# Weights stored in DRAM in the order of the partitions, and embedding rows stored by channel

**Profile.** The page is one execution under the profiler, slowest core; times in us unless marked ns, Lnnn a source line. Parts: engine busy times, 40 slices in busy tenths (PEclk is TensorE's granted clock), DMA queues, the critical chain, the costliest instruction groups (busy, mean ns, idle before and its releaser), DMA issues.

```text
span 1523.6 us, 25580 instructions; the slowest of 8 cores (1485.9 to 1523.6 us)
## 1 busy us (share of the span) xinstructions
PE 1420.4 (93%) x8589; PEld 750.3 (49%) x8589; DVE 870.5 (57%) x1651; ACT 623.8 (41%) x1358; POOL 258.7 (17%) x288
## 2 busy tenths in 40 slices
PE   3799999987877989998999999999999999999997
PEld 2455555454443444555555555544554554554443
DVE  2544656555675557665534346536656656657676
ACT  2445555434765646666222225430121121221664
POOL 2400000001274444545100001100000000000011
PEclk9899999998987999999999999999999999999999
DMA  9692734988995051117946244799889994010122
GB/s 235 102 162 61 145 78 76 165 145 186 181 191 120 29 85 37 36 36 159 153 113 137 66 88 138 121 134 162 182 129 170 192 153 75 19 29 15 56 84 84
DMA packets 123232, 172.42 MB, mean 113 GB/s; under 512 B 28990, under 2 KB 94583, under 8 KB 122336
## 3 DMA queue, kind: packets, MB, share of 16 engines
q0 software_dynamic: 55200, 43.52, 23.0%
q1 hardware_dynamic: 66368, 83.28, 22.0%
q10 hardware_dynamic: 1536, 43.99, 12.6%
HBM read 184.95 MB, written 75.68 MB: 171 GB/s over the span
## 4 chain that ended last, share of the span: by engine, by line
PE 81%; DMA 7%; issue 3%; ACT 3%; DVE 3%; POOL 2%; SPq 1%; DVEq 0%; ACTq 0%; POOLq 0%
PE psum L682 73%; DMA wi<-w_in 2%; DMA vp<-kvst 2%; PE psum L806 1%; DMA ogx<-oscr 1%; SPq L232 1%; PE psum L941 1%; DMA xt<-x 1%; PE psum L952 1%; PE psum L908 1%; ACT pr L930 1%; DMA sts<-S_s 1%; DMA smk<-qscr 1%; ACT raw L1528 1%; PE psum L1781 0%
## 5 line engine op out<-in xcount | busy, mean ns | idle before, releaser
L682 PE MATMUL psum<-wm,rT 128*128 128x512 bf16 (+1 forms) x1088 | 239.9, 379 | 0.0
L682 PE MATMUL psum<-h2T,wm 128*128 128x411 bf16 (+1 forms) x1280 | 226.3, 339 | 4.2 <-issue 3.6
L1833 DVE TENSOR_TENSOR xb<-psum,xb 128x512 f32<-128x512 f32 (+1 forms) x272 | 187.5, 690 | 43.3 <-PE psum L682 31.0
L682 PE MATMUL psum<-wr,hT 128*128 128x512 bf16 x768 | 183.1, 389 | 8.8 <-DVE sm L1517 3.5
L682 PEld LDWEIGHTS psum<-h2T,wm 128*128 128x128 bf16 x1280 | 124.5, 98 | 103.1 <-issue 6.9
L1819 DVE TENSOR_TENSOR rT<-psum,rl 128x411 bf16<-128x411 f32 (+1 forms) x160 | 93.4, 586 | 137.1 <-ACT rl L1817 137.1
L682 PEld LDWEIGHTS psum<-wm,rT 128*128 128x128 bf16 (+1 forms) x1088 | 104.7, 97 | 128.5 <-issue 3.6
L682 PE MATMUL psum<-hT,wi 128*128 128x512 bf16 x640 | 153.3, 387 | 13.8 <-DMA wi<-w_in 11.5
L1817 ACT ACTIVATE rl<-psum 128x411 f32<-128x411 f32 (+1 forms) x160 | 81.8, 512 | 174.4 <-PE psum L682 174.4
L682 PE MATMUL psum<-hT,t1w 128*128 128x411 bf16 (+1 forms) x640 | 118.7, 337 | 1.6 <-ACT sg L1686 1.0
L682 PE MATMUL psum<-wi,hT 128*128 128x512 bf16 (+1 forms) x496 | 118.2, 387 | 1.3 <-DVE kvst L845 1.3
(11 more groups left out here) (204 smaller groups left out, 1946.3 us busy)
## 6 DMA issues: line engine op xcount, KB each, us to landing
ks<-ck ACTq DMA_DIRECT2D x16, 1023.5 KB, 17.4
vs<-cv ACTq DMA_DIRECT2D x16, 1023.5 KB, 26.3
oscr<-ogs SPq DMA_DIRECT2D x32, 256.0 KB, 4.2
wm<-w_up POOLq DMA_DIRECT2D x8, 1024.0 KB, 28.2
wm<-w_dn POOLq DMA_DIRECT2D x8, 1024.0 KB, 30.0
y<-xb SPq DMA_DIRECT2D x16, 512.0 KB, 2.7
kt<-rk SPq DMA_DIRECT2D x17, 432.0 KB, 3.2
xr<-x SPq DMA_DIRECT2D x14, 512.0 KB, 3.9
```

Of the source, the lines that this page charges most:

```text
L682: ins = e.matmul(out, lhsT=l, rhs=r, start=(i == 0), stop=(i == n - 1))
L1833: dve.op(lambda e, b=b, xv=xv, rows=rows: e.tensor_tensor(out=xv, in0=ps[0:rows, b, :], in1=xv, op=ALU.add), reads=[bank_t[b], x1_t[t]], w ...
```

**Old kernel.**

| what | value |
|---|---|
| time, median of 3 runs | 1514.76 us |
| the profiled execution: its time, and its span on the slowest core (core 2) | 1526.52 us, 1523.6 us |
| spans of the 8 cores in it | 1485.9 to 1523.6 us |
| mean granted TensorE clock of the cores | 0.975 to 0.988 |
| TensorE (PE) busy | 1420.4 us, 93% |
| VectorE (DVE), ScalarE (ACT), GpSimd (POOL) busy | 870.5, 623.8, 258.7 us |
| share of the chain that ended last: PE, DMA | 81%, 7% |

**Reference program.**

```python
h = rms_norm(x, ln1)
rq, rk, rv, rg, aq, ak, av, gr, ga = jnp.split(h @ w_in, split_idx, axis=-1)   # w_in (1024, 9728)
ret_out = ...   # retention, 8 heads, then GroupNorm and a swish gate
att_out = ...   # three dilated window attentions, combined by their softmax denominators
mixed = sigmoid(gr) * (ret_out @ w_rb) + sigmoid(ga) * (att_out @ w_ab)
x = x + mixed @ w_o
u = rms_norm(x, ln2) @ w_up                                # w_up (1024, 4096)
x = x + square(relu(u)) @ w_down                           # w_down (4096, 1024)
x = x + sigmoid(x @ w_ple_gate) * (ple @ w_ple)            # ple (2048, 256), w_ple (256, 1024)
y = rms_norm(x, lnf_g)
```

**Change tried.** Every weight is laid out in DRAM as the blocks that the kernel loads, each with 128 partitions and one run of 16 KB (4 KB for the 128-column blocks of the merge) in each partition. A whole load then names a plain two-dimensional block; before, it gathered 8 (or 4) pieces of a row for each partition: 2 KB pieces for 512 columns, 4 KB for 1024, 512 bytes for 128. The half loads at the start still take half of each piece, 1 KB. The embedding rows are laid out by channel, and one transfer brings them straight into pT, issued at the block of the MLP where w_ple is loaded; the 17 loads, 34 transposes and 17 copies go. In the last stage pT is waited for as one tile.

```diff
-    pp = din("pp", [S, 256])
-    psm = din("psm", [4, 256])
+    pp = din("pp", [128, 2 * NT])
-    w_in = din("w_in", [D, 9728])
+    w_in = din("w_in", [15, 128, 4096])
+    w_g = din("w_g", [2, 8, 128, 1024])
-    w_rb = din("w_rb", [D, D])
+    w_rb = din("w_rb", [8, 128, 1024])
-    w_up = din("w_up", [D, 4096])
-    w_dn = din("w_dn", [4096, D])
+    w_up = din("w_up", [8, 128, 4096])
+    w_dn = din("w_dn", [8, 128, 4096])
...
-        src = w_in[0:1024, col0:col0 + 512].rearrange("(k p) n -> p k n", p=128)
+        src = w_in[col0 // 512].rearrange("p (k n) -> p k n", k=8)
         if not halves:
-            pool.dma(vv, src, key, writes=t, after=state["x_in"])
+            pool.dma(v, w_in[col0 // 512], key, writes=t, after=state["x_in"])
             return vv, t
         pool.dma(vv[:, :, 0:256], src[:, :, 0:256], key + "a", writes=t[0:1], after=state.get("x_in", ()))
...
-        pool.dma(v, w_in[0:1024, 512 * j:512 * (j + 1)].rearrange("(k p) n -> p k n", p=128), "wr%d" % j, writes=[t], after=after)
+        pool.dma(v, w_in[j], "wr%d" % j, writes=[t], after=after)
...
-        sp.dma(rbv[i], w_rb[0:1024, 128 * f:128 * f + 128].rearrange("(k p) n -> p k n", p=128), "rbf%d" % i, writes=[rb_t[i]])
-        for wi, c0 in ((0, 7680), (1, 8704)):
-            pool.dma(t1v[s_][wi], w_in[0:1024, c0 + 128 * f:c0 + 128 * f + 128].rearrange("(k p) n -> p k n", p=128),
-                     "t1w%d_%d" % (s_, wi), writes=[t1_t[s_][wi]])
+        sp.dma(rb2[i], w_rb[f], "rbf%d" % i, writes=[rb_t[i]])
+        for wi in range(2):
+            pool.dma(t1f[s_][wi], w_g[wi, f], "t1w%d_%d" % (s_, wi), writes=[t1_t[s_][wi]])
...
-        pool.dma(v, src.rearrange("(k p) n -> p k n", p=128), "wm%d" % i, writes=[mlp_t[i]])
+        pool.dma(mlp_slots[i], src, "wm%d" % i, writes=[mlp_t[i]])
...
-    pT_t = P.tiles(["pT%d" % t for t in range(17)], OP, 4 * NT)
+    pT_t = P.tile("pT", OP, 4 * NT)
...
-    def ple_load(t):
-    def ple_in(t):
...
         if j == 1:
-            pool.dma(wpl, w_pl[:, :].rearrange("(k p) n -> p k n", p=128), "wpl", writes=[wpl_t])
-        if 2 <= j <= 7:
-            for t in range(3 * (j - 2), min(3 * (j - 1), 17)):
-                ple_in(t)
-        if 1 <= j <= 6:
-            for t in range(3 * (j - 1), min(3 * j, 17)):
-                ple_load(t)
+            pool.dma(wpl2, w_pl[:, :], "wpl", writes=[wpl_t])
+            pool.dma(pT2, pp[:, :], "pT", writes=[pT_t])
```

More of the change, by code:

```diff
@@ L480, in build_program @@
     cv = [din("cv%d" % g, [4, WINS[g], 512]) for g in range(3)]
-    pp = din("pp", [S, 256])
-    psm = din("psm", [4, 256])
+    pp = din("pp", [128, 2 * NT])
     ln1g = din("ln1g", [1, D])
-    w_in = din("w_in", [D, 9728])
+    w_in = din("w_in", [15, 128, 4096])
+    w_g = din("w_g", [2, 8, 128, 1024])
     gng = din("gng", [D])
-    w_rb = din("w_rb", [D, D])
-    w_ab = din("w_ab", [512, D])
-    w_o = din("w_o", [D, D])
+    w_rb = din("w_rb", [8, 128, 1024])
+    w_ab = din("w_ab", [128, 4096])
+    w_o = din("w_o", [2, 128, 4096])
     ln2g = din("ln2g", [1, D])
-    w_up = din("w_up", [D, 4096])
-    w_dn = din("w_dn", [4096, D])
-    w_pl = din("w_pl", [256, D])
-    w_pg = din("w_pg", [D, D])
+    w_up = din("w_up", [8, 128, 4096])
+    w_dn = din("w_dn", [8, 128, 4096])
+    w_pl = din("w_pl", [128, 2048])
+    w_pg = din("w_pg", [2, 128, 4096])
     relb = din("relb", [32, 12])
@@ L1248, in load_wr @@
         off = OW + 8192 * (0, 4, 1, 2, 3)[j] if j < 5 else OV1
-        v = view("wr%d" % j, off, 4096, BF16).rearrange("p (k n) -> p k n", k=8)
+        v = view("wr%d" % j, off, 4096, BF16)
         t = P.tile("wr%d" % j, off, 8192)
-        pool.dma(v, w_in[0:1024, 512 * j:512 * (j + 1)].rearrange("(k p) n -> p k n", p=128), "wr%d" % j, writes=[t], after=after)
-        wr[j] = (v, t)
+        pool.dma(v, w_in[j], "wr%d" % j, writes=[t], after=after)
+        wr[j] = (v.rearrange("p (k n) -> p k n", k=8), t)
     OR = END - 12352
@@ L1623, in build_program @@
     RBOFF = [OSS, OV0 + 12288]
-    wab = view("wab", END - 8192, 4096, BF16).rearrange("p (k n) -> p k n", k=4)
+    wab2 = view("wab", END - 8192, 4096, BF16)
+    wab = wab2.rearrange("p (k n) -> p k n", k=4)
     t1_t = [None, None, None]
-    rbv = [view("rbf%d" % i, RBOFF[i], 1024, F32).rearrange("p (k n) -> p k n", k=8) for i in range(2)]
+    rb2 = [view("rbf%d" % i, RBOFF[i], 1024, F32) for i in range(2)]
+    rbv = [v.rearrange("p (k n) -> p k n", k=8) for v in rb2]
     rb_t = [None, None]
@@ L1635, in load_t1 @@
             rb_t[i] = P.tile("rbf%d" % i, RBOFF[i], 4096)
-        sp.dma(rbv[i], w_rb[0:1024, 128 * f:128 * f + 128].rearrange("(k p) n -> p k n", p=128), "rbf%d" % i, writes=[rb_t[i]])
-        for wi, c0 in ((0, 7680), (1, 8704)):
-            pool.dma(t1v[s_][wi], w_in[0:1024, c0 + 128 * f:c0 + 128 * f + 128].rearrange("(k p) n -> p k n", p=128),
-                     "t1w%d_%d" % (s_, wi), writes=[t1_t[s_][wi]])
+        sp.dma(rb2[i], w_rb[f], "rbf%d" % i, writes=[rb_t[i]])
+        for wi in range(2):
+            pool.dma(t1f[s_][wi], w_g[wi, f], "t1w%d_%d" % (s_, wi), writes=[t1_t[s_][wi]])
         dve.op(lambda e: e.tensor_tensor(out=t1v[s_][2], in0=rbv[i], in1=gcol.unsqueeze(2).broadcast_to([128, 8, 128]), op=ALU.mult),
                reads=[rb_t[i], gcol_t], writes=[t1_t[s_][2]])
-    t1v = [[view("t1w%d_%d" % (s_, i), T1OFF[s_] + 2048 * i, 1024, BF16).rearrange("p (k n) -> p k n", k=8) for i in range(3)]
-           for s_ in range(3)]
+    t1f = [[view("t1w%d_%d" % (s_, i), T1OFF[s_] + 2048 * i, 1024, BF16) for i in range(3)] for s_ in range(3)]
+    t1v = [[v.rearrange("p (k n) -> p k n", k=8) for v in vs_] for vs_ in t1f]
     load_t1(0)
     wab_t = P.tile("wab", END - 8192, 8192)
-    pool.dma(wab, w_ab[:, :].rearrange("(k p) n -> p k n", p=128), "wab", writes=[wab_t])
+    pool.dma(wab2, w_ab[:, :], "wab", writes=[wab_t])
     mix_t = P.tiles(["mix%d" % b for b in range(5)], OW, 16 * NT)
@@ L1653, in build_program @@
     bring8 = Ring(list(range(8)))
-    wo = [view("wo%d" % i, OZ + 4160 + 8192 * i, 4096, BF16).rearrange("p (k n) -> p k n", k=8) for i in range(2)]
+    wo2 = [view("wo%d" % i, OZ + 4160 + 8192 * i, 4096, BF16) for i in range(2)]
+    wo = [v.rearrange("p (k n) -> p k n", k=8) for v in wo2]
     wo_t = [P.tile("wo%d" % i, OZ + 4160 + 8192 * i, 8192) for i in range(2)]
@@ L1666, in build_program @@
     for i in range(2):
-        pool.dma(wo[i], w_o[:, 512 * i:512 * (i + 1)].rearrange("(k p) n -> p k n", p=128), "wo%d" % i, writes=[wo_t[i]])
+        pool.dma(wo2[i], w_o[i], "wo%d" % i, writes=[wo_t[i]])
     for f in range(8):
@@ L1719, in build_program, with load_m @@
     mlp_n = [0]
-    def load_m(src):
+    def load_m(src, k=8):
         i = mlp_n[0] % 6
@@ L1725, in load_m @@
             mlp_t[i] = P.tile("wm%d" % i, OWM[i], 8192)
-        k = src.shape[0] // 128
-        v = mlp_slots[i].rearrange("p (k n) -> p k n", k=k)
-        pool.dma(v, src.rearrange("(k p) n -> p k n", p=128), "wm%d" % i, writes=[mlp_t[i]])
-        return v, mlp_t[i]
+        pool.dma(mlp_slots[i], src, "wm%d" % i, writes=[mlp_t[i]])
+        return mlp_slots[i].rearrange("p (k n) -> p k n", k=k), mlp_t[i]
     def load_up(j):
-        return load_m(w_up[:, 512 * j:512 * (j + 1)])
+        return load_m(w_up[j])
     def load_dn(j):
-        return load_m(w_dn[512 * j:512 * (j + 1), :])
+        return load_m(w_dn[j], 4)
     mw = {}
@@ L1795, in build_program @@
     OP = OZ + 20608
-    pT = view("pT", OP, 2 * NT, BF16).rearrange("p (k n) -> p k n", k=2)
-    pT_t = P.tiles(["pT%d" % t for t in range(17)], OP, 4 * NT)
-    wpl = view("wpl", OP + 8256, 2048, BF16).rearrange("p (k n) -> p k n", k=2)
+    pT2 = view("pT", OP, 2 * NT, BF16)
+    pT = pT2.rearrange("p (k n) -> p k n", k=2)
+    pT_t = P.tile("pT", OP, 4 * NT)
+    wpl2 = view("wpl", OP + 8256, 2048, BF16)
+    wpl = wpl2.rearrange("p (k n) -> p k n", k=2)
     wpl_t = P.tile("wpl", OP + 8256, 4096)
-    ppring, o = ringbuf("pp", OP + 8256 + 4096, 256, BF16, 4)
+    o = OP + 8256 + 4096
     assert o <= OSS
@@ L1834, in down @@
                    reads=[bank_t[b], x1_t[t]], writes=[x1_t[t]])
-    ple = {}
-    def ple_load(t):
-        rows = 128 if t < 16 else 4
-        p_, p_t, key = ple[t] = ppring.next()
-        pool.dma(p_[0:rows, :], pp[128 * t:128 * (t + 1), :] if t < 16 else psm[:, :], key, writes=[p_t])
-    def ple_in(t):
[L1844 to L1856, removed]
     for j in range(8):
@@ L1868, in build_program @@
         if j == 1:
-            pool.dma(wpl, w_pl[:, :].rearrange("(k p) n -> p k n", p=128), "wpl", writes=[wpl_t])
-        if 2 <= j <= 7:
-            for t in range(3 * (j - 2), min(3 * (j - 1), 17)):
-                ple_in(t)
-        if 1 <= j <= 6:
-            for t in range(3 * (j - 1), min(3 * j, 17)):
-                ple_load(t)
-    wpg = [load_m(w_pg[:, 512 * i:512 * (i + 1)]) for i in range(2)]
+            pool.dma(wpl2, w_pl[:, :], "wpl", writes=[wpl_t])
```

(23 more changed lines are left out.)

**Effect.** The kernel now needs 0.58% less time.

The changed kernel took 1501.11 us, the median of 13 runs; the kernel before, run beside it, 1512.7 us. The ratio is 0.9942, with a 95% interval of 0.9918 to 0.9965: faster by 0.6%, inside the forecast range and 7 us under the 1508 us that were forecast.

A forecast was written before the change was run, and what follows sets the result against it. TensorE was taken to bound the late part, and waits for transfers the first stage. From 1514.8 us, 2.6 for transposes and 4 for less contention were subtracted, giving 1508 us, range 1495 to 1520.

The forecast's parts named there:

- Transposes, forecast 2.6 us: In the MLP's chain on TensorE, six transposes cost 0.45 us, so removing all 34 saves 2.6 us.
- "In place of 17" loads: One embedding load replaces 17 and is needed only in the last stage, some 300 us after issue; no gain counted.
- Engine time of the weights' queue: DMA engine time of weight loads, 23.0% for 55,200 packets, falls by a third to a half, mostly off the path.
- "4 us" from less contention in the first 350 us: Early, loads of x and stores freeing staging buffers gain 4 us, less than half of the 11.5 us weight wait.
- The six half loads: At the kernel's opening, 1 KB pieces remain, so the first load's 24.8 us from issue to landing stays nearly unchanged.
- The way to the other side: Early, changed order and long packets delay x loads; two more 5.9 us waits give 1524 us; slower by over 0.5%: 0.13.

**Why the prediction was right.**

Forecast was 1508 us, 6.6 us less than before, in a range of 1495 to 1520; measured were 1501.1 us beside 1512.7, a ratio of 0.9942 (0.9918 to 0.9965), which is 8.8 us of 1512.7. The forecast was a sum of two terms: 2.6 us for 34 transposes that go from TensorE, and 4 us for less contention early in the kernel. The first came out. The second did not, and a gain that the forecast had put at nothing stood in for part of it, so that the total is right partly by luck. The figures below that are not times of the slowest core are means of the eight cores' spans, called the mean core.

**The main cause is the embedding.** With the embedding alone changed the kernel took 0.9934 of before (0.9908 to 0.9960), and the mean core was 6.0 ± 1.0 us shorter; the full change, on another occasion, brought 5.5 ± 0.7 us. The weights alone, with the order of instructions that goes with them, gave 0.9955 (0.9924 to 0.9986), but only 1.5 ± 1.1 us of the mean core. Of the 6.0 us some 3 are transposes and 0.8 late loads, as told next; where the rest comes from, beyond the spread of the means, stays open.

**Transposes, forecast 2.6 us.** Right: with the embedding alone changed the part from the MLP to the end was 2.7 us shorter on cores that nothing disturbed (552.3 against 555.0 us). With the 34 transposes and 17 copies put back into the changed kernel, on data that was already there, that part was 3.1 us longer on every core (554.7 against 551.6 us), 0.7 us of which were waits in the last stage.

**"In place of 17" loads: the gain that was missed.** The prediction counted the 17 small loads as free, because the one new load has time enough. It has: it landed after 40.1 us and was needed some 423 us after its issue. But the small loads were not always in time. On one core of before a 64 KB load took up to 59.7 us from issue to landing, TensorE stood 3.2 us for it, and the next block ran 29.56 us in place of 27.88 at a lowered clock. That core took 560.4 us from the MLP to the end, undisturbed cores 555.0, and every core 551.6 after the change. In the mean of the eight cores this lateness was worth 0.8 us; but since the slowest core sets the time, a wait that strikes some cores only still counts. The Trainium skill, "DMA: Bandwidth & Descriptors" (Two DMAs through the same engine are not ordered), says that within one queue of one DMA engine descriptors start in order. The trace agrees: the small load landed right after the 1 MB load ahead of it, which itself took 59.9 us. What seems to have held both up are the copies of the caches on another queue, which then had 82.5% of the DMA engines' time against 11.4% for the weights' queue; no run took these copies away.

**Engine time of the weights' queue, forecast to fall by a third to a half.** It fell by 14%, from 350 to 301 us, although the packets went from 55,200 to 13,584. A quarter of the packets is not a quarter of the time when the same bytes are moved.

**"4 us" from less contention in the first 350 us: the step that failed.** The six half loads, which keep pieces of 1 KB, gave nothing that could be measured, as was forecast. In one execution of each the opening was no shorter with the weights alone changed (138.1 against 138.2 us), but from kernel to kernel it varies between 133.5 and 138.2 us, so a gain of a few microseconds there can be neither shown nor excluded. What the weights did give came from the whole loads: 2.8 ± 0.5 us of the mean core, measured between two kernels with the same order of instructions. And 2.4 ± 0.6 us of that was given back by the order. The net of layout and order is 0.4 us where 4 was forecast.

**Where the whole loads gave.** What can be read of it lies not early but in the MLP: 0.7 us on every core (552.3 to 551.6 us), because GpSimd issues a load of long runs sooner and the norm's small step behind the loads is no longer late; and, on 4 of the 24 profiled cores with the old layout, waits of 1.1 to 3.6 us that fit a late load of TensorE's instructions and were seen on none of 64 cores with the new one. In the kernel before two cores were 4 and 5 us longer from the MLP to the end with such a wait in it. Together this was 0.9 us of the 2.8 in the two executions compared (552.5 against 551.6 us from the MLP to the end, in the mean of the cores); where the rest lies stays open, and less contention early may be part of it.

**The way to the other side** was named rightly as the changed order, but with the wrong wait and too high a price: two more waits of 5.9 us for weights, 1524 us. In the trace GpSimd stood in a load of merge weights that the scheduler had moved one place up: it waited 4.5 us for a store, with a ready addition behind it, and TensorE's wait in the retention stage grew from 1.6 to 3.4 us in the mean of the cores. With the order of before put back, and nothing else changed, the kernel took 1495.4 us beside 1500.2. That this one load is the whole of it was not tried. The Trainium skill, "DMA: Bandwidth & Descriptors" (Anatomy of one DMA), says that the wait for a semaphore is served on the issuing sequencer before the transfer is handed on, not by the DMA engines; the trace agrees, with 3.48 and 4.51 us of idle GpSimd right before two such loads.

**What to carry to other kernels.**

Work that a better layout removes from a saturated engine is worth its own time on every core, and also the waits of its inputs on the unlucky cores, which set the time; look for loads that share the DMA engines with large copies, and compare landing time with need, core by core. When a program orders its instructions by estimated times, changing a layout changes the order as well: hold the estimates fixed once, and see what each is worth. A transfer whose buffer is not yet free should stand behind the ready work of the engine that issues it.

**What the runs showed of the hardware.**

Issuing a load costs GpSimd less when its pieces are long. Its instructions before (core 6), then after (core 6), at the start of the MLP:

```profile
934.54 0.95 POOL L232 DMA_DIRECT2D wm<-w_up  x1 [1.18 <-PE psum L1781]
935.50 0.76 POOL L232 DMA_DIRECT2D wm<-w_dn  x1
```

```profile
942.52 0.61 POOL L232 DMA_DIRECT2D wm<-w_up  x1 [0.41 <-issue]
943.13 0.54 POOL L232 DMA_DIRECT2D wm<-w_dn  x1
```

A load of 1 MB (bf16 as it lands, 2 MB of float32 in DRAM) took 0.95 us to issue in 2 KB pieces, 0.76 us in 4 KB pieces, and 0.54 to 0.61 us in 16 KB runs. The Trainium skill, "DMA: Bandwidth & Descriptors" (SWDGE vs HWDGE vs iDMA), says that GpSimd computes the descriptors of its transfers in software; that fewer of them take less of its time agrees with these rows. And it made no difference that could be measured whether pieces of 1 KB came from a compact 2 MB block or from rows 38,912 bytes apart: with compact half loads beside the changed embedding the mean of the cores' spans was 5.1 ± 0.7 us under before, with the embedding alone 6.0 ± 1.0.
